# Delta rule inverse: masks on A by GpSimd, products copied out by ScalarE

**Profiler page.** One profiled execution on the slowest core, in us unless ns is written; L12 is line 12 of the kernel. 1 busy time (PEld: TensorE's weight loads), 2 busy tenths in 40 slices (PEclk: granted clock), 3 DMA queues, 4 the chain that ended last, 5 costly groups with the idle time before them and its releaser, 6 DMA issues.

```text
span 896.6 us, 17940 instructions
## 1 busy us (share of the span) xinstructions
PE 881.0 (98%) x7098; PEld 815.5 (91%) x7098; DVE 587.4 (66%) x955; ACT 524.5 (58%) x924; POOL 24.5 (3%) x36
## 2 busy tenths in 40 slices
PE   9999999999999999999999999999999999999997
PEld 6988899999998999999989898999988999999986
DVE  4589765555556666678787878566767555555576
ACT  6478744444446765655867576746458444444463
POOL 4100300000000000000000000000000000000000
PEclk9999999999999999999999999999999999999999
DMA  9813765555554454544414141425555565565541
GB/s 282 271 58 125 182 193 187 187 187 187 187 187 141 141 189 144 172 152 142 142 49 142 49 142 55 136 96 188 188 199 190 166 206 190 172 196 194 174 156 47
DMA packets 107656, 143.24 MB, mean 160 GB/s; under 512 B 3033, under 2 KB 95449, under 8 KB 107601
## 3 DMA queue, kind: packets, MB, share of 16 engines
q1 hardware_dynamic: 105648, 137.60, 47.7%
q0 software_dynamic: 1744, 4.67, 2.2%
q10 hardware_dynamic: 208, 0.20, 0.1%
HBM read 141.41 MB, written 1.05 MB: 159 GB/s over the span
## 4 chain that ended last, share of the span: by engine, by line
PE 88%; ACT 5%; DVE 5%; issue 2%; DMA 0%; ACTq 0%; DVEq 0%
PE ps L1826 17%; PE ps L1828 16%; PE ps L1827 16%; PE ps L1832 9%; PE ps L1834 9%; PE ps L1833 9%; PE ps L2206 2%; PE ps L2193 1%; PE ps L2214 1%; ACT wh L638 1%; PE ps L1923 1%; PE ps L2181 1%; DVE h L1274 1%; DVE R L1239 0%; DVE R L1263 0%
## 5 line engine op out<-in xcount | busy, mean ns | idle before, releaser
L1203 DVE TENSOR_TENSOR wl<-w_raw,wh 128x1024 fp32r<-128x1024 f32 x251 | 304.8, 1223 | 220.4 <-ACT wh L638 219.7
L1826 PE MATMUL ps<-xTh,wh 128*128 128x256 f32 (+1 forms) x1160 | 330.8, 285 | 1.6 <-DVE xTl L1229 0.8
L1828 PE MATMUL ps<-xTh,wl 128*128 128x256 f32 (+1 forms) x1160 | 326.3, 281 | 0.0
L1827 PE MATMUL ps<-xTl,wh 128*128 128x256 f32 (+1 forms) x1160 | 326.3, 281 | 0.0
L638 ACT ACTIVATE wh<-w_raw 128x1024 fp32r<-128x1024 f32 x251 | 263.4, 1054 | 81.1 <-PE ps L1834 60.1
L1826 PEld LDWEIGHTS ps<-xTh,wh 128*128 128x128 f32 x1160 | 219.0, 189 | 5.4 <-issue 3.2
L1827 PEld LDWEIGHTS ps<-xTl,wh 128*128 128x128 f32 x1160 | 218.3, 188 | 1.9 <-issue 1.0
L1828 PEld LDWEIGHTS ps<-xTh,wl 128*128 128x128 f32 x1160 | 219.3, 189 | 0.0
L1832 PE MATMUL ps<-wh,y 128*128 128x512 f32 x224 | 87.9, 392 | 0.0
L1834 PE MATMUL ps<-wh,y 128*128 128x512 f32 x224 | 87.6, 391 | 0.0
L1833 PE MATMUL ps<-wl,y 128*128 128x512 f32 x224 | 87.1, 389 | 0.0
(11 more groups left out here) (382 smaller groups left out, 1272.4 us busy)
## 6 DMA issues: line engine op xcount, KB each, us to landing
w_raw<-in_w_in_dram SPq DMA_DIRECT2D x42, 1024.0 KB, 5.2
w_raw<-in_w_ff_dram SPq DMA_DIRECT2D x32, 1024.0 KB, 5.3
w_raw<-in_w_ffn_gate_dram SPq DMA_DIRECT2D x11, 1024.0 KB, 5.3
w_raw<-in_w_ffn_up_dram SPq DMA_DIRECT2D x11, 1024.0 KB, 5.4
w_raw<-in_w_ffn_down_dram SPq DMA_DIRECT2D x11, 1024.0 KB, 5.0
w_raw<-in_w_out_dram SPq DMA_DIRECT2D x8, 1024.0 KB, 5.0
w_raw<-in_w_proj_a_dram SPq DMA_DIRECT2D x4, 1024.0 KB, 5.1
w_raw<-in_w_proj_b_dram SPq DMA_DIRECT2D x4, 1024.0 KB, 5.1
```

The lines of the kernel that those rows point to most:

```text
L1203: TT(low_part, raw_unit(SLOT[p], j, layout), high_part.bitcast(F32), ALU.subtract).then_inc(w_lo, 1)
L1826: mm(out, wh_, xh, start=first, stop=False)
L1827: mm(out, wh_, xl, start=False, stop=False)
L1828: return mm(out, wl_, xh, start=False, stop=last)
```

**Old kernel.**

- time, median of 3 runs: 898.35 us (898.32 to 898.42)
- span of the profiled execution: 896.6 us
- TensorE (PE) busy: 881.0 us, 98% of the span
- VectorE (DVE) busy: 587.4 us, 66%
- ScalarE (ACT) busy: 524.5 us, 58%
- GpSimd (POOL) busy: 24.5 us, 3%
- chain that ended last: PE 88%, ACT 5%, DVE 5%, issue 2%
- granted TensorE clock: 9 tenths or more in all 40 slices

**Task.**

```python
L = GDN_CHUNK   # 64
decay = jnp.exp(jnp.where(causal, gc[..., :, None] - gc[..., None, :], -jnp.inf))
k_beta = k * beta[..., None]
a_low = jnp.where(strict, jnp.einsum("bhnid,bhnjd->bhnij", k_beta, k) * decay, 0.0)
t_mat = a_low + jnp.eye(L, dtype=f32)
rhs = jnp.concatenate([v * beta[..., None], k_beta * jnp.exp(gc)[..., None]], axis=-1)
sol = lax.linalg.triangular_solve(t_mat, rhs, left_side=True, lower=True, unit_diagonal=True)
u, w = sol[..., :dv], sol[..., dv:]
```

**Change tried.** GpSimd multiplies `A_` by the masks of levels 1 to 5 ahead of the inverse and puts the five results into `A_lv`, in a place that the masks of the attention no longer need. `times_a` reads `A_lv`, so its products need no mask. The copy from PSUM to `PM_` moves from VectorE to ScalarE (`product_copy`), twice in each of six levels. ScalarE's other work of stage 5, in rounds 0 to 2 nine steps of exponentials and four first taps of a convolution, which stood ahead, is spread: up to three steps behind the two copies of a level. In the last round the Sigmoid on `ga` now stands behind the twelve copies. TensorE waits for all five levels of `A_lv` before the first product. Besides, two semaphores are merged into others and one wait becomes a link.

```diff
         low = (r64 // (2 * b) == k64 // (2 * b)) & (r64 % (2 * b) >= b) & (k64 % (2 * b) < b)
-        c[:, level_mask(n)] = np.tile(low.T if n else low[:, 0::2], (2, 1))
+        c[:, level_mask(n)] = np.tile(low if n else low[:, 0::2], (2, 1))
     c[:, C_ID2:C_MOBA] = np.tile(np.eye(HB, dtype=np.float32), (2, 1))
...
+        A_lv = cst[:, C_MOBA:C_MOBA + 5 * 4 * HB].rearrange("p (l r n) -> p l r n", l=5, r=4)
...
+            for i in range(PAIRS):
+                pool.wait_ge(A_out, i + 1)
+                if i:
+                    for g in range(2):
+                        pool.wait_ge(lv_p[g], i * 6)
+                for lv in range(1, 6):
+                    mask = cst[:, level_mask(lv)].unsqueeze(1).to_broadcast([P, 4, HB])
+                    for b in range(2):
+                        part = slice(HB * b, HB * b + HB)
+                        ins = pool.tensor_tensor(A_lv[part, lv - 1, :, :], A_[part, :, part], mask[part], ALU.mult)
+                    ins.then_inc(levels_out, 1)
...
                 for m in range(4):
                     act.activation(cvn[:, m, :], raw[:, 2 + m, 0:S], ACT.Copy, scale=cw[:, 0, m:m + 1])
+                    yield
...
                 if s == 5:
+                    between = iter(()) if final else (step for work in (decay_steps(a + 1), first_taps(a)) for step in work)
+                    for lv in range(1, 7):
+                        for g in range(2):
+                            product_copy(g, lv, a)
+                        for _ in range(3):
+                            next(between, None)
                     if final:
                         act.activation(ga, ga, ACT.Sigmoid).then_inc(sig_a, 1)
-                    else:
-                        act.wait_ge(t12_out, a + 2)
-                        first_taps(a)
-                        decays(a + 1)
                     for g in range(2):
                         act.wait_ge(lv_xt[g], a * 6 + 5)
                     act.activation(XT_[0:HB, :, 0:HB], XTc[0:HB, :, :], ACT.Copy)
...
-            def decays(b):
+            def decay_steps(b):
 
                 act.wait_ge(t12_out, b + 1)
                 act.activation(eg, mb[:, 256:512].rearrange("p (j n) -> p j n", j=2), ACT.Exp)
+                yield
                 for pr in range(4):
                     c, j = pr // 2, pr % 2
                     act.activation(dt_[:, pr, :], dt_[:, pr, :], ACT.Exp, bias=sc[:, 2, c, j:j + 1])
+                    yield
                     ins = act.activation(dl_[:, pr, :], dl_[:, pr, :], ACT.Exp, bias=sc[:, 1, c, j:j + 1])
-                ins.then_inc(dt_out, 1)
+                    if pr == 3:
+                        ins.then_inc(dt_out, 1)
+                    yield
+
+            def decays(b):
+                for _ in decay_steps(b):
+                    pass
+
+            def product_copy(g, lv, a):
+
+                act.wait_ge(lv_p[g], a * 6 + lv)
+                rows_ = P if lv < 6 else HB
+                act.activation(PM_[0:rows_, 2 * g:2 * g + 2, :], acc[0:rows_, 3 * g, 0:P].rearrange("p (j n) -> p j n", j=2), ACT.Copy).then_inc(lv_pm[g], 1)
...
                         dve.wait_ge(xt0_ps, a * 2 + (g + 1))
                         dve.tensor_copy(XTc[:, 2 * g:2 * g + 2, :], pairs(acc[:, 1 + 2 * g, 0:P])).then_inc(xt0_out, 1)
-                    for g in range(2):
-                        masked(g, 1, a)
                     for lv in range(1, 6):
                         for g in range(2):
                             dve.wait_ge(lv_zt[g], a * 6 + lv)
@@ -1618,7 +1646,6 @@
                         for g in range(2):
                             dve.wait_ge(lv_zx[g], a * 5 + lv)
                             grow(Xc[:, 2 * g:2 * g + 2, :], lv, 0, half_blocks(pairs(fm[:, g, 0:P]), lv, 0)).then_inc(lv_x[g], 1)
-                            masked(g, lv + 1, a)
...
-            def masked(g, lv, a):
-
-                dve.wait_ge(lv_p[g], a * 6 + lv)
-                if lv < 6:
-                    mask = cst[:, level_mask(lv)].unsqueeze(1).to_broadcast([P, 2, HB])
-                    TT(PM_[:, 2 * g:2 * g + 2, :], pairs(acc[:, 3 * g, 0:P]), mask, ALU.mult).then_inc(lv_pm[g], 1)
-                else:
-                    dve.tensor_copy(PM_[0:HB, 2 * g:2 * g + 2, :], pairs(acc[0:HB, 3 * g, 0:P])).then_inc(lv_pm[g], 1)
...
                     if lv < 6:
                         for part in blocks:
-                            last = mm(out[part], A_[part, pr, part], XTc[part, pr, :], start=True, stop=True)
+                            last = mm(out[part], A_lv[part, lv - 1, pr, :], XTc[part, pr, :], start=True, stop=True)
                     else:
                         last = mm(out[0:HB], A_[HB:P, pr, 0:HB], XTc[HB:P, pr, :], start=True, stop=True)
...
                 pe.wait_ge(kv_out, a + 1)
+                pe.wait_ge(levels_out, a * 5 + 5)
                 for g in range(2):
                     times_a(g, 1, a)
```

More of the change, by code:

```diff
@@ L389, in build @@
         u_ready = sem("u_ready")
+        row_ps, row_out = sem("norm_scale_row_in_psum"), sem("norm_scale_row_ready")
         ut_ps = sem("uT_in_psum")
@@ L402, in build @@
         i_act, p_ready = sem("lru_input_gate_ready"), sem("attn1_p_ready")
-        s1_sink, gelu_out = sem("attn1_sink_exp"), sem("gelu_ready")
+        gelu_out = sem("gelu_ready")
         hid_s, hid_hi, hid_lo = (sem(n) for n in ("hid_square", "hid_hi", "hid_lo"))
@@ L428, in build @@
         swi_a, swi_m, swi_hi, swi_lo = (sem(n) for n in ("ffn2_silu", "ffn2_hidden", "ffn2_hid_hi", "ffn2_hid_lo"))
-        p_loaded, pT_ps, pT_hi, pT_lo, e_root, e_out = (sem(n) for n in (
-            "ple_loaded", "ple_pT", "ple_pT_hi", "ple_pT_lo", "ple_root", "ple_rows_ready"))
+        pT_ps, pT_hi, pT_lo, e_root = (sem(n) for n in (
+            "ple_pT", "ple_pT_hi", "ple_pT_lo", "ple_root"))
+        levels_out = sem("inv_A_levels_ready")
         fin_sig, fin_out, stored = sem("final_sigmoid"), sem("out_ready"), sem("out_stored")
@@ L599, in _ @@
             pool.memset(raw[:, :, 0:3], 0.0).then_inc(filled, 1)
+            for i in range(PAIRS):
[9 more added lines that the diff above has]
+                    ins.then_inc(levels_out, 1)
             pool.wait_ge(mg_lo, 4)
-            pool.dma_start(p_in, A["p_2"][0, 0].rearrange("(t p) n -> p t n", p=P)).then_inc(p_loaded, 16)
+            pool.dma_start(p_in, A["p_2"][0, 0].rearrange("(t p) n -> p t n", p=P)).then_inc(small2, 16)
             for n in range(5, 9):
@@ L759, in soft @@
                 if QH - 1 in heads:
-                    act.activation(sx[:, b, 16:24], sx[:, b, 16:24], ACT.Exp).then_inc(s1_sink, 1)
+                    act.activation(sx[:, b, 16:24], sx[:, b, 16:24], ACT.Exp).then_inc(s1_exp, 1)
             def pT_copy(b):
@@ L1341, in soft_sums @@
             def soft_sums(b):
-                dve.wait_ge(s1_sink, b + 1)
-                dve.wait_ge(s1_exp, QH * (b + 1))
+                dve.wait_ge(s1_exp, (QH + 1) * (b + 1))
                 link(TT(sx[:, b, 0:8], sx[:, b, 0:8], sx[:, b, 16:24], ALU.add))
@@ L1801, in _ @@
             for t in range(NT):
-                STT(e_row[:, t, :], e_row[:, t, :], st[:, 20 + t:21 + t], gain[:, 0, :], ALU.mult, ALU.mult).then_inc(e_out, 1)
-            dve.wait_ge(e_out, NT)
+                ins = STT(e_row[:, t, :], e_row[:, t, :], st[:, 20 + t:21 + t], gain[:, 0, :], ALU.mult, ALU.mult)
+            link(ins)
             for n in range(2 * NT):
@@ L2363, in _ @@
             pe.wait_ge(mg_lo, 3)
-            pe.wait_ge(p_loaded, 16)
+            pe.wait_ge(small2, 16 * 9)
             for t in range(NT):
```

**Estimate beforehand.** The prediction took TensorE to bound the kernel, busy 881.0 of 896.6 us. It summed 898.35 + 3.0 (Sigmoid) + 1.0 (level loop) + 0.5 (late ScalarE copies) = 902.8 us, range 899.8 to 906.5.

**Outcome.** The kernel now needs 1.2% more time.

The changed kernel took 909.75 us (median of 4 runs, 909.04 to 910.23) where the kernel before took 898.34 us: ratio 1.0125, interval 1.0114 to 1.0137. That is 11.4 us slower, where the forecast was 4.5 us slower with a range up to 906.5 us.

What follows compares the result with a forecast made beforehand.

Steps and rivals of the forecast that it cites:

- whether the masks would be ready in time: GpSimd's masking between A and the inverse: ten operations of about 0.6 us, 6 us within over 11, so TensorE shouldn't wait.
- VectorE is not what TensorE waits for: Outside the inverse: VectorE gains some 13 us over four inverses, but TensorE doesn't wait for it there, so that gives nothing.
- The Sigmoid behind the product copies: Last round: table load 1.28, Sigmoid 1.91 and two copies 0.85 us make stage 6 begin 3.0 us later.
- The loop of a level: Inverse: ScalarE's copy replaces VectorE's masking copy, 0 to 0.09 us more a level, 0 to 2 us over 24; taken 1.0.
- The prediction's upper bound, 0.38 us: ScalarE's product copy in the inverse: nearest row, with a scale, takes 0.38 us; a bare copy may take 0.3.
- VectorE was relieved of the masked copies: Inverse, strongest way to the other side: earlier additions and a 0.22 us ScalarE copy save 4.8 us, giving 896.5; faster 0.08.
- ScalarE late between copies: Inverse: where first taps stand before a copy on in-order ScalarE, it comes some 0.2 us late, about 0.5 us in all.

**Why the prediction was wrong.**

**The main cause, which the prediction had at zero: GpSimd's masking slows VectorE.** The prediction asked only whether the masks would be ready in time (estimated 6 us within 11 us). They were: they took 8.2 to 9.2 us a round, and TensorE never waited for them. But while GpSimd works from SBUF, VectorE's operations with SBUF operands take turns with it: four gating operations took 2.84 us instead of 1.14, over three rounds a mean of 764 ns each instead of 347. Copies with a single input in SBUF were slowed too (128x512: a mean of 744 ns instead of 427). VectorE has a backlog in that stage, and its last items, the exponents and the first copy of the inverse, are what TensorE waits for. With GpSimd's masking alone left out, the changed kernel fell from 909.75 to 903.11 us; the masking alone, with its results unused, brought the kernel before from 898.4 to 904.89. That is 6.6 and 6.5 us of the 11.4: by the traces some 5.5 us of TensorE coming late to the inverse in the first three rounds, and 1.2 us of matmuls at half clock (1.2 GHz) behind one idle stretch. In the last round, where VectorE has no next pair to prepare and was not late, the masking cost nothing.

This agrees with the Trainium skill, SBUF — State Buffer, section "Who interferes with whom": a VectorE instruction with two inputs in SBUF contends with a GpSimd instruction that reads SBUF, and the port pair that they share is an exclusive lock. The gating reads two tensors in SBUF and alternates with GpSimd's operations; the same section says that one with at most one SBUF input, outside the two-port modes, does not contend, and an operation on PSUM and one SBUF tensor kept its 0.68 us in the same stretch.

**VectorE is not what TensorE waits for: this step failed.** The prediction said that outside the inverse VectorE's time does not count, because TensorE is busy 98% of the span. That held for VectorE getting faster, and not for it getting slower. The second round of the kernel before, timeline: VectorE's exponents, TensorE's transposes, and VectorE's copy of them, which TensorE's next matmuls wait for:

```profile
493.54 0.68 DVE L1653 TENSOR_TENSOR R<-cst,ps 128x512 f32<-128x512 f32 x1
...
494.25 0.68 PE L2223 MATMUL ps<-cst,R 64*64 64x64 f32 x16
...
494.75 0.53 DVE L1611 COPY R<-ps 128x128 f32<-128x128 f32 x2 [0.52 <-PE ps L2223]
```

VectorE ended the exponents at 494.22 us and waited 0.52 us for TensorE: that was all its slack, and the timeline showed it beforehand. In the changed kernel the order is turned round:

```profile
497.47 0.68 PE L2241 MATMUL ps<-cst,R 64*64 64x64 f32 x16
...
498.43 0.68 DVE L1671 TENSOR_TENSOR R<-cst,ps 128x512 f32<-128x512 f32 x1
499.02 0.49 DVE L1641 COPY R<-ps 128x128 f32<-128x128 f32 x2
```

The transposes were there at 498.15 us, VectorE's copy began at 499.02, and TensorE stood idle for 1.3 us.

**The Sigmoid behind the product copies: right in mechanism, short in size.** The Sigmoid of the last round now stands behind the twelve product copies and ahead of the copies that stage 6 of TensorE waits for. Forecast were 3.0 us of wait, from table load, Sigmoid and two copies. Measured were 2.8 us of wait, and then 1.7 us more, because TensorE ran at 1.2 GHz behind the gap (the stretch from stage 6 to stage 9 took 8.5 us instead of 6.8). Without the Sigmoid the changed kernel took 904.31 us, 5.4 us less; its traced execution was 5.8 us shorter, 4.5 us of it in the last round, and 1.2 us in the second inverse, where the half clock did not come that time. The prediction had no term for the clock, which was full all through the delta rule in the trace of the kernel before.

**The loop of a level: the sum had 1.0 us for it, and the traces show none.** ScalarE's copy of 128x128 from PSUM takes 0.28 us, VectorE's masked copy 0.29. A level takes 1.76 us against 1.78. The prediction's upper bound, 0.38 us, was that of a copy with a scale from SBUF. That VectorE was relieved of the masked copies brought hardly anything either: with masking and Sigmoid left out, three of the four inverses were 0.07 to 0.08 us shorter than before.

**ScalarE late between copies: 0.5 us forecast for the taps, 0.7 us measured for something else.** The prediction put it down to first taps of the convolution standing ahead of a copy. In the first inverse a table load of 1.28 us for the first exponential fell between the copies of levels 1 and 2 and kept TensorE waiting 0.9 us, which made that inverse 0.7 us longer; the following inverses needed no load. The Trainium skill, ScalarE: Activation LUTs, section "What ACT_TABLE_LOAD costs", gives the 1283 ns and adds a drain of some 1380 ns; here the next operation starts 0.02 us behind the load, so in this kernel the load alone is the price.

With masking and Sigmoid both out, the kernel took 898.59 us, ratio 1.0003 to before (0.9994 to 1.0013): these two terms, with the clock behind them, are the whole outcome as far as the runs can tell. Singly they are worth 6.6 and 5.4 us, together 11.2: by the traces the half clock in the second inverse went away with either, so it is in both single figures. What stays open is when an idle stretch brings the half clock: behind the same wait of 1.3 us ahead of the second inverse it came in one traced execution (0.52) and stayed away in another (1.00), and in the changed kernel waits of 1.6 and 1.3 us ahead of the first and the third inverse did not bring it.

**What to carry to other kernels.**

Work moved to an idle GpSimd is not free for VectorE: look at which VectorE operations with SBUF operands fall into its time, and at how much slack VectorE has up to the next thing that TensorE waits for, in both directions. When copies on the critical loop go to an in-order engine, go through everything that stood ahead of them on it, table loads included, and see what it now stands ahead of. And price an idle stretch of TensorE of one to three microseconds with what its clock may take afterwards, here nothing or 1.2 to 1.7 us.

**What the runs showed of the hardware.**

A multiplication of 64x256 in fp32 took GpSimd 640 ns in the median and 794 in the mean of forty. With VectorE at work in SBUF both went on in step: VectorE's gating operation of 347 ns took 764 ns in the mean. GpSimd is held as well: the multiplication that began at 485.96 us, half a microsecond into a VectorE subtraction of 128x1024 (1.54 us instead of 1.22), took 1.53 us.

A stretch at 1.2 GHz lasted 3.4 us each time and came behind a wait of TensorE of 1.3 to 2.6 us, in an inverse with hardly any DMA traffic (a share of 0.02) as well as in the last round with much of it (0.64). In the traced executions it came in inverse 1 of the changed kernel, in inverse 0 of the kernel before with the masks added, and behind the Sigmoid twice; in that of the kernel with only the Sigmoid left out it did not come at all, though one of its other executions had a mean clock of 0.997.
